# Weight transfers of 256 rows, a semaphore per granule, and the weights' high part multiplied first

## The edit

A transfer brings 256 rows instead of 512, with a semaphore for each half slot; it is issued once the one granule that it overwrites has been split. ScalarE waits for the granule's own transfer. In `multiply`, TensorE waits for `hi_ready`, makes the eight products with `w_hi`, then waits for `lo_ready` and makes the four with `w_lo`. The first job's transfers, set off ahead of the loop, are halved likewise. The products, their number and the bytes moved stay the same.

```diff
-        raw_loaded = [sem(f"raw_loaded{i}") for i in range(CPJ)]
+        raw_loaded = [sem(f"raw_loaded{i}") for i in range(GPJ)]
...
-
-                wait(sp, lo_ready, J * GPJ + 2 * q + 2 - GPJ)
-                w = src(q)
-                sp.dma_start(raw[:, q, :, :].rearrange("p a b -> p (a b)").rearrange(
-                    "p (j n) -> p j n", j=rows // P), w.rearrange("(j p) n -> p j n", p=P)) \
-                    .then_inc(raw_loaded[q], 16)
+                w = src(q).rearrange("(j p) n -> p j n", p=P)
+                m = rows // P // 2
+                for half in range(2):
+
+                    wait(sp, lo_ready, J * GPJ + 2 * q + half + 1 - GPJ)
+                    sp.dma_start(raw[:, q, 2 * half:2 * half + 2, :].rearrange("p a b -> p (a b)").rearrange(
+                        "p (j n) -> p j n", j=m), w[:, half * m:(half + 1) * m, :]) \
+                        .then_inc(raw_loaded[2 * q + half], 16)
...
-                if half == 0:
-                    wait(act, raw_loaded[slot], (J + (1 + r // GPJ)) * 16)
+                wait(act, raw_loaded[r % GPJ], (J + (1 + r // GPJ)) * 16)
...
+                wait(pe, hi_ready, J * GPJ + r + 1)
+                for k in range(2):
+                    kt = 2 * r + k
+                    for t in range(NT):
+                        for p in range(2):
+                            nc.tensor.matmul(acc[par][t][:, :], lt[p][:, kt, t * P:(t + 1) * P],
+                                             w_hi[:, r % 4, k, :], start=(kt == 0 and p == 0), stop=False)
                 wait(pe, lo_ready, J * GPJ + r + 1)
                 for k in range(2):
                     kt = 2 * r + k
-                    hi, lo = w_hi[:, r % 4, k, :], w_lo[:, r % 4, k, :]
                     for t in range(NT):
-                        a_hi = lt[0][:, kt, t * P:(t + 1) * P]
-                        a_lo = lt[1][:, kt, t * P:(t + 1) * P]
-                        o = acc[par][t][:, :]
-                        nc.tensor.matmul(o, a_hi, hi, start=(kt == 0), stop=False)
-                        nc.tensor.matmul(o, a_hi, lo, start=False, stop=False)
-                        last = nc.tensor.matmul(o, a_lo, hi, start=False, stop=(kt == KT - 1))
+                        last = nc.tensor.matmul(acc[par][t][:, :], lt[0][:, kt, t * P:(t + 1) * P],
+                                                w_lo[:, r % 4, k, :], start=False, stop=(kt == KT - 1))
                 last.then_inc(granules_done, 1)
...
-                sp.dma_start(raw[:, c, :, :], w_block(c).rearrange("(j p) n -> p j n", p=P)).then_inc(raw_loaded[c], 16)
+                for half in range(2):
+                    sp.dma_start(raw[:, c, 2 * half:2 * half + 2, :],
+                                 w_block(c).rearrange("(j p) n -> p j n", p=P)[:, 2 * half:2 * half + 2, :]) \
+                        .then_inc(raw_loaded[2 * c + half], 16)
```

## The computation

```python
def hybrid_layer(x, ...):                       # the first block
    h = rms_norm(x, ln1_w)
    proj = h @ w_in
    ...
    o_a = nsa_attention(...)                    # compressed, selected and windowed attention
    o_b = gated_deltanet(...)
    x = x + (g_a * (o_a @ w_pa) + g_b * (o_b @ w_pb)) @ w_o
    h = rms_norm(x, ln2_w)
    return x + jnp.square(jax.nn.relu(h @ w_up)) @ w_down

def second_block(x, ...):                       # fox_branch, then retention_branch
    h = x
    for i in range(DEPTH_2):
        ...                                     # y: h @ w_in, attention or retention, gate, @ w_out
        h = layer_norm(DEEPNORM_ALPHA * h + y, ln_gain[i], ln_bias[i])
    return h
```

## The kernel as it stood

| what | value |
|---|---|
| device time, median of 3 | 2958.01 us (2956.99 to 2962.77) |
| device time of the profiled execution | 2958.05 us |
| span of the profile | 2956.4 us |
| TensorE busy (PE) | 2839.4 us, 96%, 13554 products |
| VectorE busy (DVE) | 1650.9 us, 56% |
| ScalarE busy (ACT) | 1306.7 us, 44% |
| w_lo subtraction (L268) | 924 of 1227 ns |
| w_hi rounding (L260) | 924 of 1060 ns |
| transfers of the queue that brings the weights (q1) | 488.80 MB, 54.2% of the 16 DMA engines' span |
| weight transfer of 1 MB, issue to landing | 5.1 us as a rule |
| mean granted TensorE clock | 0.983 of full speed |

### Profiler output for the unedited kernel

The page is one execution under the profiler, slowest core; times in us unless marked ns, Lnnn a source line. Parts: engine busy times, 40 slices in busy tenths (PEclk is TensorE's granted clock), DMA queues, the critical chain, the costliest instruction groups (busy, mean ns, idle before and its releaser), DMA issues.

```text
span 2956.4 us, 34417 instructions
## 1 busy us (share of the span) xinstructions
PE 2839.4 (96%) x13554; PEld 2365.9 (80%) x13554; DVE 1650.9 (56%) x1884; ACT 1306.7 (44%) x1626; POOL 64.6 (2%) x65
## 2 busy tenths in 40 slices
PE   8999898899999999999999999999989999999997
PEld 7778786787878888888888888888878888888886
DVE  5555755645565555545555656556557555555556
ACT  5554534423434444434444454444444444344442
POOL 1000000000000000000000000000000000000000
PEclk9999999999999999999999999999989999999998
DMA  8754422314565655565565669679645555555563
GB/s 229 232 166 141 137 70 77 110 58 157 185 215 188 193 192 186 185 198 186 187 195 183 185 148 165 175 156 171 208 150 176 186 173 185 189 183 179 182 208 134
DMA packets 254025, 504.38 MB, mean 171 GB/s; under 512 B 8536, under 2 KB 17016, under 8 KB 252992
## 3 DMA queue, kind: packets, MB, share of 16 engines
q1 hardware_dynamic: 250512, 488.80, 54.2%
q0 software_dynamic: 3216, 13.59, 1.8%
q10 hardware_dynamic: 160, 0.04, 0.0%
HBM read 498.72 MB, written 3.67 MB: 170 GB/s over the span
## 4 chain that ended last, share of the span: by engine, by line
PE 75%; issue 20%; DMA 2%; DVE 1%; ACT 1%; POOL 1%; ACTq 0%; DVEq 0%; POOLq 0%
PE acc L296 22%; PE acc L298 22%; PE acc L297 22%; DMA bias_by_distance<-arena 1%; PE mx L337 1%; PE acc L1658 1%; PE acc L1656 1%; PE acc L1657 1%; DMA arena<-bias_by_distance 0%; POOL sm L426 0%; ACT w_hi L260 0%; ACT arena L500 0%; DVE w_lo L268 0%; DMA res<-in_x 0%; PE mx L1736 0%
## 5 line engine op out<-in xcount | busy, mean ns | idle before, releaser
L268 DVE TENSOR_TENSOR w_lo<-raw,w_hi 128x1024 fp32r<-128x1024 f32 x924 | 1133.1, 1227 | 1159.5 <-ACT w_hi L260 1146.0
L260 ACT ACTIVATE w_hi<-raw 128x1024 fp32r<-128x1024 f32 x924 | 979.2, 1060 | 1462.2 <-PE acc L298 1388.9
L296 PE MATMUL acc<-w_hi,lt_b_hi 128*128 128x512 f32 x1792 | 708.0, 395 | 2.9 <-DVE lt_b_lo L2360 2.5
L298 PE MATMUL acc<-w_hi,lt_b_lo 128*128 128x512 f32 x1792 | 698.9, 390 | 0.0
L297 PE MATMUL acc<-w_lo,lt_b_hi 128*128 128x512 f32 x1792 | 698.3, 390 | 0.0
L296 PE MATMUL acc<-w_hi,lt_a_hi 128*128 128x512 f32 x1696 | 674.9, 398 | 7.2 <-DVE w_lo L268 7.2
L298 PE MATMUL acc<-w_hi,lt_a_lo 128*128 128x512 f32 x1696 | 665.7, 393 | 0.0
L297 PE MATMUL acc<-w_lo,lt_a_hi 128*128 128x512 f32 x1696 | 665.4, 392 | 0.0
L296 PEld LDWEIGHTS acc<-w_hi,lt_b_hi 128*128 128x128 f32 x1792 | 337.1, 188 | 73.1 <-DVE lt_b_lo L2360 2.9
L298 PEld LDWEIGHTS acc<-w_hi,lt_b_lo 128*128 128x128 f32 x1792 | 336.9, 188 | 71.0
L297 PEld LDWEIGHTS acc<-w_lo,lt_b_hi 128*128 128x128 f32 x1792 | 337.3, 188 | 69.8 <-issue 1.9
(11 more groups left out here) (355 smaller groups left out, 1726.4 us busy)
## 6 DMA issues: line engine op xcount, KB each, us to landing
raw<-in_ret_w_in SPq DMA_DIRECT2D x96, 1024.0 KB, 5.1
raw<-in_w_in SPq DMA_DIRECT2D x84, 1024.0 KB, 5.0
raw<-in_w_up SPq DMA_DIRECT2D x64, 1024.0 KB, 5.3
raw<-in_w_down SPq DMA_DIRECT2D x64, 1024.0 KB, 5.1
raw<-in_fox_w_in SPq DMA_DIRECT2D x64, 1024.0 KB, 7.7
raw<-in_ret_w_out SPq DMA_DIRECT2D x34, 1024.0 KB, 5.1
raw<-in_w_o SPq DMA_DIRECT2D x16, 1024.0 KB, 5.1
raw<-in_fox_w_out SPq DMA_DIRECT2D x16, 1024.0 KB, 5.1
```

Source lines behind the costliest of these rows:

```text
L260: nc.scalar.activation(w_hi[:, r % 4], raw[:, slot, 2 * half:2 * half + 2, :], ACT.Copy).then_inc(hi_ready, 1)
L268: nc.vector.tensor_tensor(w_lo[:, r % 4], raw[:, slot, 2 * half:2 * half + 2, :], w_hi[:, r % 4].bitcast(F32), ALU.subtract) \
L296: nc.tensor.matmul(o, a_hi, hi, start=(kt == 0), stop=False)
L298: last = nc.tensor.matmul(o, a_lo, hi, start=False, stop=(kt == KT - 1))
```

## Forecast, written ahead of the run

The prediction took TensorE's products as the bound, leaving only its idle time to gain: three waits at 1.2 to 1.3 us, 3.8 us at most, taken as 3 us. It forecast 2955 us, range 2949 to 2961.

## On the chip

About level: a run takes 0.21% less time than it did.

The changed kernel takes 2951.38 us (median of 19 runs, 2945.74 to 2956.34) against 2957.14 us before (19 runs beside it). The ratio is 0.9979, with a 95% interval from 0.9972 to 0.9986: it is faster, by 4 to 8 us. The two profiled executions took 2951.13 us and 2958.05 us.

A forecast was written before the change was run, and what follows sets the result against it.

The forecast's parts named there:

- within 0.2%: Whole kernel: time within 0.2% of before, chance 0.77; faster by over 0.2% 0.15, slower by over 0.2% 0.08.
- The pitch and the products stay, and a wait that is met shows no gap: TensorE mid-run: products, weight loads and the 227 ns pitch stay; a granule's wait already met adds no gap.
- The feared 70 us for a second wait: Each granule's second wait stops TensorE's products, 0.08 us on some 870 granules: 70 us, time 3028 us.
- Each wait can shrink by at most one subtraction of 1.23 us: TensorE's three waits for w_lo, 7.2 us in all: each shrinks by at most 1.23 us with the high part first.
- Halving the transfers removes no wait; apart from the start, no weight is late: Weight transfers: slots are filled about eight granules ahead and transfers land in 5.1 us, so halving removes no TensorE wait.
- 1.3 us at the start: Start: w_hi is there at 11.53 us, tokens' low part at 11.58, first product at 12.93; 1.3 us to be had.
- Three times 1.2 to 1.3 us, of which I take 3: TensorE's three waits for w_lo: 3.8 us at most to be gained together, of which 3 us was taken.
- the giving back that it expected: Two later waits for w_lo: part of their gain likely lost at the next wait for VectorE's own chains.

## Afterwards

### Why the prediction came out too small

The forecast was 3 us less, 2955 us, and "within 0.2%" as the likeliest. Measured were 2951.4 us, 5.8 us less, a ratio of 0.9979 (0.9972 to 0.9986). **The main cause: two stops of TensorE of 3 us each, at 80 and at 880 us, of which the change removes the first whole and the second but for 0.84 us.** Its waits for `w_lo` fell from 7.2 us to 0.8. Compared product by product, the first place gave 3.4 us and the second 3.8, of a difference of 7.0 between one trace of each kernel.

The measured time lies in the stated range, 2949 to 2961 us, but in part by luck: the range reached 6 us to either side, while one term of its sum gave nothing and the two others were too small, for causes that it had ruled out. Whether the gain passes the 0.2% that it set as a line is not settled, as the interval reaches from 0.14% to 0.28%.

- **"The pitch and the products stay, and a wait that is met shows no gap": held.** TensorE's busy time went from 2839.4 to 2837.7 us, and the pitch is 227 ns in both traces with twice the waits. The feared 70 us for a second wait did not come.
- **"Each wait can shrink by at most one subtraction of 1.23 us": failed.** It took for granted that `w_hi` comes one subtraction ahead of `w_lo`. At 880 us `w_hi` had long been there (rounded from 868.25 to 869.31 us, for products due at 877), while VectorE was held for 8.6 us by its wait for x from memory, which stands ahead of the subtractions. What bounds the gain there is the length of the eight high products, 1.81 us: the stop went from 3.05 to 0.84 us (some 0.3 us of it as x landed sooner), and with it went a fall of the clock to half, worth 1.6 us. With the wait for `w_lo` moved back ahead of the high products, the stop was 2.73 us again, and the clock fell.
- **"Halving the transfers removes no wait; apart from the start, no weight is late": failed.** One was. The profile had it: ScalarE waited 9.28 us for a weight transfer, which took 32 us to land instead of 5.1, as a store of the bias table by GpSimd ran from 40.6 to 77.7 us. Looking at TensorE's waits alone, the prediction read "waits for `w_lo`" as waits for VectorE. With the transfers halved and the old order the stop was gone; with the new order and the old transfers 2.1 us of it stayed; with the store halved in the kernel before, its 1 MB transfer landed at 65.2 us and the stop was gone too.
- **"1.3 us at the start": did not stay.** The first product came 0.92 us earlier, but the granted clock rose at 14.20 us instead of 11.18, and the 201st product started 0.14 us later than before.
- **"Three times 1.2 to 1.3 us, of which I take 3": the sum was mis-sized.** Its terms were 1.3, 1.2 and 1.2 us; they measured -0.1, 3.4 and 3.8. Of the giving back that it expected, 0.5 us shows behind the second place.

The Trainium skill, page "DMA: Bandwidth & Descriptors", section "Issuing engines are not separate DMA queues", says that transfers started by the sync, scalar or gpsimd engine run on the same 16 DMA engines and interleave. The trace of the kernel before agrees: while GpSimd's store ran, a load issued by SyncE took 32 us instead of 5.1, and with the store halved 16.9. The same page's section "Rules for kernel authors" of the Trainium skill advises 1 MiB or more per transfer for the greatest bandwidth. The traces agree: 512 KB transfers of one matrix landed in 3.6 us where those of 1 MB took 5.0, so half the bytes took more than half the time, and the weights' queue rose from 54.2% to 58.4% of the 16 DMA engines' span. TensorE lost nothing by it: the one wait for `w_lo` that is left, 0.84 us, is the one behind x.

### What to carry to other kernels

A wait named after the last engine in a row (here VectorE's subtraction) has to be followed to its first link before its worth is bounded: here one stop began in a memory store and the other in a reload, and neither in the subtraction. A large transfer that lands as one piece is late as a whole beside a long store, while its first half with a semaphore of its own can be in time; here that cost TensorE nothing, as the DMA engines had time to spare. Where an operand comes in two parts, await each just ahead of its own products: the products of the first then cover whatever delays the second, not only the step that makes it.

### What the runs showed of the hardware

- A store of 1.5 MB by GpSimd took 37.1 us, and a 1 MB load issued 6 us into it took 32.3 us; with half the store (20.0 us) such a load took 16.9.
- The granted clock's first rise came 2.8 us (before) to 8.5 us (half the store) behind TensorE's first instruction, and in both orders of the products it varied (2.8 to 8.5 us with the old one, 4.3 to 5.9 with the new). In the changed kernel, where it came 5.6 us behind, the earlier first product bought nothing. A stop of 2.56 to 3.05 us at about 877 us was followed by half clock in three kernels, and one of 2.76 us in a fourth was not; what decides it is open here. The fall cost 1.6 us.
